# A hybrid decoder layer on eight cores: the rows of the weight blocks in another order in memory, read through a view of three dimensions

### Which function is being tuned?

```python
h_n = rmsnorm(h, norm_mix_g)
proj = h_n @ w_in                       # 1024 x 3072: q, k, v of two groups of 8 heads
h = h + mixed @ w_out                   # dilated attention and stick-breaking attention, then 1024 x 1024
h = h + memory_cross_attention(rmsnorm(h, norm_mem_g), mem_n, w_q_mem, w_kv_mem, ..., w_o_mem)
x_n = rmsnorm(h, norm_ffn_g)
q = (x_n @ w_q_peer)                    # 1024 x 2048: 8 heads, two halves of 128
# per token and head: top 16 of 128 keys on each side, top 16 of their sums -> expert numbers
ue, ve = peer_u[experts], peer_v[experts]        # 16384 x 1024 each, float32
y = einsum('thk,thkd->td', gate * gelu(einsum('td,thkd->thk', x_n, ue)), ve)
h = h + y
```

### What was edited?

The tensor `weights` has the same size and the same pitch of 2304 floats, and each partition receives the same 8 KB. In memory, row r * 16 + e of a block now holds what partition e * 8 + r receives: first the first row of each of sixteen groups of eight partitions, then the second row of each, and so on. Before, memory row p belonged to partition p. The 31 loads of `weights` read this through a view of three dimensions (16 groups, 8 rows at a distance of 16 rows, 2048 floats). The two pieces of the first block, the inputs, the keys and the expert tables stay as they are.

```diff
+LANES = 16
...
-                    sp.dma_start(ring[SLOT[n]], weights[n - 1, :, 0:WHALF]).then_inc(w_loaded[SLOT[n]], 16)
+                    rows = weights[n - 1, :, 0:WHALF].rearrange("(r e) n -> e r n", e=LANES)
+                    sp.dma_start(ring[SLOT[n]], rows).then_inc(w_loaded[SLOT[n]], 16)
...
-    weights = np.pad(np.stack(split[1:]), ((0, 0), (0, 0), (0, PITCH - WHALF)))
+    by_lane = [w.reshape(LANES, P // LANES, WHALF).transpose(1, 0, 2).reshape(P, WHALF) for w in split[1:]]
+    weights = np.pad(np.stack(by_lane), ((0, 0), (0, 0), (0, PITCH - WHALF)))
```

### Where does the old version spend its time?

One profiled execution on the slowest core, in us unless ns is written; L12 is line 12 of the kernel. 1 busy time (PEld: TensorE's weight loads), 2 busy tenths in 40 slices (PEclk: granted clock), 3 DMA queues, 4 the chain that ended last, 5 costly groups with the idle time before them and its releaser, 6 DMA issues.

```text
span 215.2 us, 3931 instructions; the slowest of 8 cores (211.5 to 215.4 us)
## 1 busy us (share of the span) xinstructions
PE 132.7 (62%) x1504; PEld 94.7 (44%) x1504; DVE 126.6 (59%) x444; ACT 65.8 (31%) x165; POOL 61.3 (29%) x77
## 2 busy tenths in 40 slices
PE   5799979999999998788683450025300000166873
PEld 4699869888868785685352220012100000011220
DVE  0199876648884534621239859998867798800001
ACT  2673287667863652211323240120000000100000
POOL 5000008000000000000006777775555566571000
PEclk9999999999999999999999575558755555575799
DMA  5999999999999999999999999999999999999811
GB/s 141 260 329 330 333 319 327 340 334 332 344 335 329 324 329 337 329 338 297 315 341 337 341 321 326 309 318 327 338 336 317 311 343 328 336 301 335 278 77 30
DMA packets 13873, 66.01 MB, mean 307 GB/s; under 512 B 2750, under 2 KB 3006, under 8 KB 8736
## 3 DMA queue, kind: packets, MB, share of 16 engines
q1 hardware_dynamic: 5696, 37.00, 52.5%
q0 software_dynamic: 8064, 28.72, 40.6%
q10 hardware_dynamic: 96, 0.07, 0.1%
HBM read 70.48 MB, written 0.13 MB: 328 GB/s over the span
## 4 chain that ended last, share of the span: by engine, by line
DMA 53%; PE 19%; DVE 7%; POOL 7%; ACT 5%; issue 5%; SPq 2%; DVEq 0%; POOLq 0%; ACTq 0%
DMA spare_room<-uv_rows,weighed_i 21%; DMA room<-weights 18%; DMA room<-uv_rows,expert_i 13%; PE ps L510 8%; PE ps L522 3%; POOL room L480 3%; POOL spare_room L485 3%; ACT w_hi L904 3%; PE ps L601 2%; PE ps L535 1%; PE ps L583 1%; SPq L402 1%; PE ps L624 1%; PE ps L668 1%; ACT room L883 1%
## 5 line engine op out<-in xcount | busy, mean ns | idle before, releaser
L837 PE MATMUL ps<-room,k_memt 128*32 128x256 f32 x192 | 18.3, 493 | 55.9 <-DMA room<-uv_rows,weighed_i 36.8
L837 PEld LDWEIGHTS ps<-room,k_memt 128*32 128x32 f32 x192 | 6.0, 131 | 68.0 <-issue 47.3
L480 POOL DMA_INDIRECT room<-uv_rows,expert_i x8 | 7.7, 968 | 77.6 <-DVE expert_i L1450 75.0
L1482 DVE SCALAR_TENSOR_TENSOR room<-room,ps 128x1024 f32<-128x1024 f32 x20 | 24.0, 1220 | 5.0 <-DMA room<-uv_rows,expert_i 4.8
L492 POOL DMA_INDIRECT room<-uv_rows,weighed_i x16 | 15.8, 990 | 9.7 <-issue 3.6
L601 PE MATMUL ps<-room,turned 128*32 128x256 f32 x192 | 13.3, 424 | 8.3 <-DMA room<-weights 8.1
L1151 DVE TENSOR_TENSOR ring_lo<-room,w_hi 128x2048 fp32r<-128x2048 f32 x6 | 13.7, 2289 | 5.0 <-ACT w_hi L904 5.0
L1099 ACT ACTIVATE acts<-dots,root_of 128x4 f32<-128x4 f32 (+1 forms) x9 | 2.7, 297 | 43.6 <-DVE room L1482 24.4
L1528 DVE TENSOR_TENSOR mem_rows<-mem_rows,ps 64x256 f32<-64x256 f32 x1 | 0.4, 411 | 24.2 <-PE ps L837 24.2
L522 PE MATMUL ps<-stage,x_room 128*128 128x256 f32 x64 | 14.2, 381 | 0.0
L522 PEld LDWEIGHTS ps<-stage,x_room 128*128 128x128 f32 x64 | 12.1, 190 | 2.0 <-issue 0.4
(11 more groups left out here) (247 smaller groups left out, 295.1 us busy)
## 6 DMA issues: line engine op xcount, KB each, us to landing
room<-weights SPq DMA_DIRECT2D x31, 1024.0 KB, 17.3
room<-first_weights SPq DMA_DIRECT2D x2, 512.0 KB, 9.4
mem_rows<-mem SPq DMA_DIRECT2D x1, 1024.0 KB, 24.9
stage<-keys SPq DMA_DIRECT2D x1, 1024.0 KB, 9.8
x_room<-first_x SPq DMA_DIRECT2D x1, 608.0 KB, 6.2
x_room<-late_x SPq DMA_DIRECT2D x1, 512.0 KB, 7.4
room<-uv_rows,expert_i POOLq DMA_INDIRECT x20, 30.1
room<-uv_rows,weighed_i POOLq DMA_INDIRECT x16, 23.6
```

The costliest lines, as they stand in the source:

```text
L480: pool.indirect_dma_start(out=gathered[home], out_offset=None, in_=uv_rows, in_offset=bass.IndirectOffsetOnAxis(ap=picked, axis=0),).then_ ...
L837: ins = pe.matmul(ps[q * OWN:(q + 1) * OWN, EXPERT_BANK, 0:FQ], spread[:, j, :], v_homes[j][:, q * FQ:(q + 1) * FQ], start=(j == 0), stop= ...
L1482: dve.scalar_tensor_tensor(row, row, 1.0, x_rep, ALU.mult, ALU.mult, accum_out=dots[:, j:j + 1]).then_inc(dots_done, 1)
```

### How long did it take before?

| what | before |
|---|---|
| time, median of 3 runs | 216.06 us (214.72 to 217.23) |
| the profiled execution's own time | 217.56 us |
| its span, slowest core (range of the cores) | 215.2 us (211.5 to 215.4) |
| PE busy | 132.7 us, 62% |
| DVE busy | 126.6 us, 59% |
| DMA moved | 66.01 MB, mean 307 GB/s |
| q1 (loads by SyncE), q0 (indirect loads by GpSimd) | 37.00 MB, 28.72 MB |
| waits on DMA in the chain that ended last | 53% |

### What did the forecast say?

The prediction took the stream of data through the 16 DMA engines to bound the kernel. With weight loads keeping their rate, its sum was 0 on the path that sets the end; it forecast 215.8 us, range 212.5 to 219.0.

### Faster or slower?

The kernel now needs 18.6% more time.

The changed kernel takes 256.0 us (median of 4 runs, 253.4 to 256.8), the kernel before 216.6 us beside it. The ratio is 1.186, with a 95% interval of 1.179 to 1.193: 18.6% slower, 39.4 us.

A forecast was written before the change was run, and what follows sets the result against it.

The forecast's parts named there:

- the stream of data bounds the kernel: Weight stage: the 16 DMA engines are 99 to 100% busy at 331 and 336 GB/s, so the data stream sets the time.
- the change moves only addresses: 31 weight loads: no byte or packet removed, so they keep their rate, within a per cent.
- the same 20.5 GB/s for each engine: Queues q1 (weights) and q0 (randomly placed rows) run at this equal rate, so row order is not the limit.
- The term of the sum: Weight loads on the path that sets the end: rate kept, so a change of 0 us.
- a loss of rate passes in full: Weight stream: any slowdown reaches kernel time whole, while some of a gain would be lost.
- The price of up to 1.0 us for each per cent: Weight loads: 32.5 MB at 331 GB/s is 98 us of stream, so each per cent of rate is worth this.
- The way to the slower side: Weight stream: neighbouring rows collide in memory, 331 to 313 GB/s, 5.8% of 98 us, 221.7 us; slower by over 1%: chance 0.24.

### Why was the prediction wrong?

The main cause of the measured 39.4 us is that the weight loads lost 28% of their rate, and they lost it on the side where they write, not where they read. With 16 as its first dimension the view deals the 128 partitions to the 16 DMA engines in groups of eight in a row, and engines that stand 8 partitions apart get in each other's way on the write into SBUF. The numbers that show it: the view alone, with the rows of memory in their old order, took 253.2 us against 215.6; the changed view measured by itself gave 216 to 234 GB/s, and 249 to 306 GB/s as soon as its groups held seven rows in place of eight, read with the same steps; plain loads cut into halves of 64 partitions, with no third dimension, made the whole kernel 47 us slower. The sum closes: 32.5 MB at 238 GB/s, about the mean of the rates from 233 to 248 that the changed kernel shows in its weight stage, are 137 us, and at the 331 GB/s of before (315 to 336 in its windows) 98 us; the difference is 38 us, and GpSimd's first indirect load starts 38.5 us later.

That the engines get contiguous groups is inferred from these rates; the packet records don't name the engine. The Trainium skill, SBUF — State Buffer, section Door 1: The DMA port swizzle, says that four partitions and the four that lie 32 further share one of 16 ports. By that rule sixteen engines whose partitions lie 8 apart reach 8 ports at a time, and 7 apart 14 or 15; the traces agree in direction, with 209 to 223 GB/s for loads of sixteen partitions 8 apart and 246 to 281 for sixteen 7 apart. The first is what eight ways carry at 8192 bytes in 309 ns each, 212 GB/s, an estimate from the packet rows; why the second stays below the 301 to 387 GB/s of plain loads in the same program is open. The Trainium skill, DMA: Bandwidth & Descriptors, section The descriptor swizzle, says that a plain transfer to 128 partitions gives each engine the eight partitions of one port, four and four. The profile of before agrees as far as it shows anything: 68% of its weight and key packets of 8 KB took at most 320 ns, with a median of 309 ns, as if alone.

Point by point:

- That the stream of data bounds the kernel was right: the DMA engines were at a share of 0.99 to 1.02 in the weight stage of both kernels, and the first indirect load of expert rows moved from 112.5 to 151.0 us with the stream.
- That the change moves only addresses, so that the weight loads keep their rate, was the step that failed. Bytes, packets and the contents of each partition stayed, but the rate fell from 331 to about 238 GB/s, because the view also moved the dealing of partitions to the engines, and with it the place to which sixteen engines write at one moment. Nothing in the prediction looked at the side that is written.
- From weights and expert rows at the same 20.5 GB/s for each engine the prediction took it that the order of rows is not the limit. About memory this was a right conclusion: plain loads of rows only 2304 bytes apart ran at 305 to 356 GB/s. But both kinds of load took 309 ns for a median packet of 8 KB, and neither had a view with 16 as its first dimension, so the comparison said nothing on another dealing. The term of the sum, set to 0, was 39.4 us.
- That a loss of rate passes in full held: the stream took 38 us longer and the kernel 39.4 us. The price of up to 1.0 us for each per cent holds for small changes only. The rate fell by 28%, which would be 28 us by it; a lower rate costs more than in proportion (331 / 238 - 1 = 39% of 98 us).
- The way to the slower side named the wrong cause (collision of neighbouring rows in memory) and the wrong size (a stream slower by 5.8%, 221.7 us). The slowest rate that the kernel before showed was taken as a floor, though nothing held a new form of load to it. The range ended at 219.0 us, below even this way's own 221.7.

### What carries over to other kernels?

By the rates measured here, the form of a load's view decides which partitions the DMA engines write side by side; keep all 128 partitions as the first dimension of both sides, and put any further splitting behind it (with rows in two pieces behind the partitions the kernel took 216.6 us, ratio 0.999 to 1.008). Cutting a load into halves of the partitions is no harmless change either: it cost 47 us. Before pricing a new view of a load, time that form by itself beside the old one and look at the packets: a median that has moved from 309 to some 550 ns at the same size, with the engines still "busy", is sharing on the way, not more work.

### What did the runs show of the hardware that was not expected?

- Plain loads that write 64 partitions each run at 208 to 217 GB/s, where plain loads over all 128 run at 301 to 387 GB/s in the same program, with a DMA share near 1.0 in both.
- Which partitions are written side by side counts for more than the order of memory: in plain loads neighbouring rows against far ones made no difference that could be seen (305 to 356 GB/s against 301 to 387), and through the changed view little or none (256.0 us with neighbouring rows, 253.2 us with rows far apart).
- An issue of the changed view took 537 ns (median) in place of 398 ns in this kernel. The queue that issues has 0% of the chain that ended last.
